# First products of each stage interleaved over several PSUM banks

## The diff under test

A function picks, for every stage, the first steps of its first chunk, and TensorE runs each such group at the place of its first member: it waits for the free banks and the weights of all members, then goes through the 8 `hn` tiles in the outer loop and through the members' products in the inner one. A group is two G steps (4 banks), three P steps (2 with a ring of 4), four VB steps, or four VO steps with g = 0. For P, the matmuls with the embedding are issued first. The steps stay where they are for all other engines, and the counts of the semaphores stay the same, with increments of 2 where one product now stands for two.

```diff
+def entry_groups(order):
+
+    groups = {}
+    ring = ALL[1]
+    for s in order:
+        if s[0] == "RING":
+            ring = s[1]
+        elif s[0] == "G" and s[4] < 2 and s[5] % 2 == 0:
+            groups.setdefault(("G",) + s[1:4], []).append(s)
+        elif s[0] == "P" and s[3] < (3 if len(ring) == 8 else 2) and s[4] % 2 == 0:
+            groups.setdefault(("P",) + s[1:3], []).append(s)
+        elif s[0] == "VB" and s[2] % 8 < 4:
+            groups.setdefault(("VB", s[1]), []).append(s)
+        elif s[0] == "VO" and s[2] % 8 < 4 and s[3] == 0:
+            groups.setdefault(("VO", s[1]), []).append(s)
+    return {g[0]: g for g in groups.values()}, {s for g in groups.values() for s in g[1:]}
...
+            first_of, rest_of = entry_groups(order)
+
+            def entry(group):
+                k = group[0][0]
+                units = []
+                for s in group:
+                    tl = weight_tiles(s)
+                    if k != "VO" or s[4] == 0:
+                        banks_free(s)
+                    for t in tl:
+                        weights(t)
+                    if k == "G":
+                        cols = slice((s[4] % 2) * 128, (s[4] % 2) * 128 + 128)
+                        units += [(A.bank[s][x], tl[x], cols) for x in range(2)]
+                    elif k == "P":
+                        tp, tj, tg = tl
+                        d = s[3]
+                        units.append((A.bank[s][0], tg, slice((d % 2) * 128, (d % 2) * 128 + 128)))
+                        pj = wtile(tj)[:, :].rearrange("p (a b) -> p a b", a=2)
+                        for q in range(2):
+                            mm(bank(A.bank[s][1]), pj[:, q, d * 128:(d + 1) * 128], w512(tp)[:, q, :], q == 0, q == 1)
+                    elif k == "VB":
+                        units.append((A.bank[s][0], tl, s[2]))
+                    elif s[4] == 0:
+                        units.append((A.bank[s][0], tl + weight_tiles(s[:4] + (1,)), s[2]))
+                s = group[0]
+                sl = slot_of(stage_of(s), s[5] if k == "G" else s[4]) if k in ("G", "P") else (s[2] // 4) % 2
+                base = N("hn", s)
+                for q in range(NKC):
+                    pe.wait_ge("hn", base + q + 1)
+                    for b, t, x in units:
+                        if k in ("G", "P"):
+                            g = mm(bank(b), w256(t)[:, q, x], HN[sl][:, q, :], q == 0, q == NKC - 1)
+                        else:
+                            g = mm(bank(b), HN[sl][:, q, (x % 4) * 128:(x % 4) * 128 + 128], w512(t[q // 4])[:, q % 4, :], q == 0, q == NKC - 1)
+                        if q == NKC - 1:
+                            g.then_inc(sems["mm"], 2 if k in ("P", "VO") else 1)
+
             for s in order:
                 k = s[0]
-                if k == "N0":
+                if s in rest_of:
+                    continue
+                if s in first_of:
+                    entry(first_of[s])
+                elif k == "N0":
```

## The program it belongs to

```python
def swiglu(h, wg, wu, wd):
    return (jax.nn.silu(h @ wg) * (h @ wu)) @ wd
...
for i in range(DEPTH):
    h = h + 0.5 * swiglu(rms_norm(h, norm_ffn_a[i]), ffn_a_wg[i], ffn_a_wu[i], ffn_a_wd[i])
    hn = rms_norm(h, norm_mix[i])
    mix = even_mixer(hn, ...) if i % 2 == 0 else odd_mixer(hn, ...)   # h @ w_in, attention, @ w_out
    h = h + mix
    h = h + 0.5 * swiglu(rms_norm(h, norm_ffn_b[i]), ffn_b_wg[i], ffn_b_wu[i], ffn_b_wd[i])
    gate = jax.nn.sigmoid(rms_norm(h, norm_ple[i]) @ ple_gate[i])
    h = h + gate * (p[i] @ ple_proj[i])
return rms_norm(h, final_norm)
```

## The kernel as it stood

| what | before |
|---|---|
| median of 3 runs | 3198.32 us (3192.34 to 3223.03) |
| the profiled execution | 3202.18 us, span of its slowest core 3200.6 us |
| spans of the 8 cores | 3183.8 to 3200.6 us |
| PE busy | 2937.4 us (92%), 14918 matmuls |
| DVE busy | 1728.1 us (54%) |
| ACT busy | 1399.4 us (44%) |
| POOL busy | 392.9 us (12%) |
| chain that ended last | PE 69%, DVE 12%, ACT 7%, DMA 4%, issue 4% |
| DMA | 341.02 MB in packets, mean 107 GB/s |

### One profiled run, no edit

The page is one execution under the profiler, slowest core; times in us unless marked ns, Lnnn a source line. Parts: engine busy times, 40 slices in busy tenths (PEclk is TensorE's granted clock), DMA queues, the critical chain, the costliest instruction groups (busy, mean ns, idle before and its releaser), DMA issues.

```text
span 3200.6 us, 39782 instructions; the slowest of 8 cores (3183.8 to 3200.6 us)
## 1 busy us (share of the span) xinstructions
PE 2937.4 (92%) x14918; PEld 1277.9 (40%) x15216; DVE 1728.1 (54%) x2683; ACT 1399.4 (44%) x1890; POOL 392.9 (12%) x712
## 2 busy tenths in 40 slices
PE   7998898979899989999888999999996999999997
PEld 2443333433334433433322444434442445544443
DVE  2215898449789988723388414561136424665116
ACT  2111365644466556667566315741110315763114
POOL 0000032111112201200100001210010001210000
PEclk9999999999999999999999999999998999999999
DMA  7458644566434334443544644544488745657443
GB/s 139 76 106 166 142 73 79 114 137 155 106 56 79 65 50 80 102 96 89 127 107 111 127 79 100 113 76 81 88 160 184 154 73 108 151 143 144 74 69 82
DMA packets 173038, 341.02 MB, mean 107 GB/s; under 512 B 63536, under 2 KB 83760, under 8 KB 172848
## 3 DMA queue, kind: packets, MB, share of 16 engines
q0 software_dynamic: 55456, 190.41, 36.1%
q1 hardware_dynamic: 117392, 148.06, 15.7%
HBM read 465.88 MB, written 62.91 MB: 165 GB/s over the span
## 4 chain that ended last, share of the span: by engine, by line
PE 69%; DVE 12%; ACT 7%; DMA 4%; issue 4%; SPq 2%; POOL 0%; DVEq 0%; ACTq 0%; POOLq 0%
PE pp L1218 69%; DVE hn L1632 2%; SPq L1972 2%; DVE t L1629 2%; ACT eX L1472 2%; DVE I L1632 1%; DMA vO<-vs 1%; DVE mk L1637 1%; DMA rope<-rope 1%; DVE stg L1730 1%; DMA qk_s<-stg 1%; ACT eO L1472 1%; DVE act L1629 1%; DVE ptmp L1629 1%; ACT L1472 1%
## 5 line engine op out<-in xcount | busy, mean ns | idle before, releaser
L1218 PE MATMUL pp<-hn,w 128*128 128x512 bf16 x7075 | 1633.2, 383 | 88.6 <-DVE hn L1632 28.7
L1218 PEld LDWEIGHTS pp<-hn,w 128*128 128x128 bf16 x7232 | 694.7, 98 | 972.8 <-issue 85.9
L1218 PE MATMUL pp<-act,w 128*128 128x512 bf16 x2707 | 641.2, 381 | 25.1 <-issue 9.8
L1629 DVE TENSOR_TENSOR act<-sg,pp 128x512 bf16<-128x512 f32 x352 | 240.3, 685 | 638.7 <-PE pp L1218 618.4
L1472 ACT ACTIVATE sg<-pp 128x512 f32<-128x512 f32 x416 | 247.2, 596 | 729.5 <-PE pp L1218 714.3
L1218 PEld LDWEIGHTS pp<-act,w 128*128 128x128 bf16 x2816 | 254.6, 98 | 340.4 <-issue 53.2
L1472 ACT ACTIVATE eX<-pp 128x1024 bf16<-128x1024 f32 (+1 forms) x270 | 254.4, 966 | 185.0 <-PE pp L1218 183.7
L1472 ACT ACTIVATE sq<-h 128x1024 bf16<-128x1024 f32 x144 | 151.5, 1056 | 415.1 <-DVE h L1632 232.0
L1632 DVE SCALAR_TENSOR_TENSOR hn<-h,gsb,rstd 128x512 bf16<-128x512 f32 x256 | 174.7, 747 | 83.2 <-ACT rstd L1472 83.2
L1632 DVE SCALAR_TENSOR_TENSOR h<-pp,h 128x512 f32<-128x512 f32 x128 | 88.2, 690 | 222.6 <-PE pp L1218 221.7
L1632 DVE SCALAR_TENSOR_TENSOR I<-rb,WI,I 128x512 f32<-128x512 f32 (+3 forms) x280 | 187.9, 671 | 21.7 <-ACT rb L1472 14.3
(11 more groups left out here) (115 smaller groups left out, 2282.5 us busy)
## 6 DMA issues: line engine op xcount, KB each, us to landing
w<-ffn_a_wg POOLq DMA_DIRECT2D x44, 512.0 KB, 7.0
w<-ffn_a_wu POOLq DMA_DIRECT2D x44, 512.0 KB, 8.7
w<-ffn_b_wg POOLq DMA_DIRECT2D x44, 512.0 KB, 6.8
w<-ffn_b_wu POOLq DMA_DIRECT2D x44, 512.0 KB, 9.3
w<-ffn_a_wd POOLq DMA_DIRECT2D x32, 512.0 KB, 7.8
hs<-h SPq DMA_DIRECT2D x32, 512.0 KB, 6.5
h<-hs SPq DMA_DIRECT2D x32, 512.0 KB, 8.9
w<-ffn_b_wd POOLq DMA_DIRECT2D x32, 512.0 KB, 7.2
```

The lines of the kernel that those rows point to most:

```text
L1218: return pe.op(eng.matmul(out, lhsT=lhsT, rhs=rhs, start=start, stop=stop))
L1629: return dve.op(eng.tensor_tensor(out=out, in0=a, in1=b, op=op))
```

## Expected

The prediction took TensorE, busy 92% of the span, as the bound. Its terms, -5 (projections) - 9 (gated inputs and start) + 10 (four-bank stages) = -4 us, led from 3198 to about 3194 us; it predicted 3193 us, range 3177 to 3210.

## Measured

The edit cost 0.7% of the run time.

The changed kernel took 3221.22 us (median of 22 runs) beside 3199.13 us for the kernel before (median of 22). The ratio is 1.007, with a 95% interval of 1.0057 to 1.0084: the change costs about 22 us.

What follows compares the result with a forecast made beforehand.

Steps and rivals of the forecast that it cites:

- What bounds the kernel: Whole kernel: TensorE, busy 92% of the span; the change can fill its 43.3 us in 54 waits for normalised tiles.
- The embedding stages and the start: Four gated inputs and the very start: roughly 2 us of tile waits each, nearly all hidden by three products, 9 us won.
- The projections: Four projection stages: 14 us of TensorE idle at entry filled, but the rope table wait absorbs part; 5 us won.
- The four-bank stages: Three feed-forward, one gated input, one value stage: the pair takes all banks, next product waits; 5 x 2 = 10 us lost.
- Feed-forward stages in mid-kernel: Feed-forward stages in mid-kernel: they find their tiles ready and win nothing.
- The way named as the strongest to a slower end: Four-bank stages: search work on VectorE makes every entry cost 6 us instead of 2, projections return nothing; +30 - 9, 3219 us.

## Afterwards

### Why the prediction was wrong

The forecast was no change, 3193 us with a range up to 3210; the kernel became 0.7% slower, 3221 us.

**Main cause.** A group keeps TensorE busy while the normalised tiles arrive, but TensorE's head start was not what the stages end on. In three of the four embedding stages the first gate product is now ready last, together with two others, and all behind it starts late: the three stages took 101.6 us instead of 91.9, 9.7 of the 14.3 us found in the stages. Of the 3.2 us in each, 1.7 are the late start and the rest is time at the lower clock. With these groups cut from three products to two, and nothing else grouped, the three stages took 92.8 us; with three, and nothing else grouped, 99.9 us. In the third projection the group frees two weight tiles early, and their loads push back the value stores that the softmax waits behind: 192.0 us instead of 186.3; with the value products grouped and those loads held until the rope tables had landed it took 185.8 us.

**What bounds the kernel: half right.** The forecast took TensorE as the bound, and its waits for tiles as what can be filled. These waits (43.3 us on the slowest core, 44.5 on core 4) are real, and 23.6 us of them went on core 4. It failed as a bound: filling them mostly moved TensorE to the next wait.

**The embedding stages and the start, forecast 9 us won: the step that failed most.** The forecast took some 2 us of waits at each entry as won. In the embedding stages they were 1.5 us and they went, but I counted TensorE's waits at the entry and not the chain of VectorE behind it. In each of these stages VectorE has ptmp (the gate times the embedding product), the sum into h and the second chunk's eight tiles to write, in that order. Timeline of core 4 before, from the first matmul of the stage:

```profile
2828.09 1.03 PE L1218 MATMUL pp<-hn,w 128*128 128x512 bf16 x4
...
2832.24 1.28 ACT L1472 ACT_TABLE_LOAD   x1 [2.02 <-PE pp L1218]
...
2834.23 0.69 DVE L1629 TENSOR_TENSOR ptmp<-sg,pp 128x512 f32<-128x512 f32 x1 [2.52 <-ACT sg L1472]
```

and after, where the stage starts at 2837.9:

```profile
2844.38 1.28 ACT L1532 ACT_TABLE_LOAD   x1 [4.17 <-PE pp L1236]
...
2846.37 0.69 DVE L1689 TENSOR_TENSOR ptmp<-sg,pp 128x512 f32<-128x512 f32 x1 [4.67 <-ACT sg L1532]
...
2862.23 1.27 PE L1236 MATMUL pp<-hn,w 128*128 128x512 bf16 x2 [2.20 <-DVE hn L1692]
```

ptmp starts 8.5 instead of 6.3 us into the stage. The norm sum of the second chunk follows the group, so the last of its tiles is written 25.0 instead of 23.2 us into it; TensorE, which gets there at about the same time as before, stands still 2.2 us for one of them instead of 0.6. With only these groups in the kernel, the granted clock and the busy times ahead of that wait and from it on were (us; busy us and number of TensorE's matmuls, its weight loads, VectorE, ScalarE and GpSimd; granted clock, DMA share, GB/s):

```profile
2823.00:2847.00 24.00, 21.06 (x95) 8.79 (x93) 15.62 (x24) 12.31 (x16) 2.76 (x4) 1.00 1.01 257
2847.00:2857.00 10.00, 8.78 (x33) 3.59 (x34) 8.50 (x14) 4.88 (x7) 0.00 (x0) 0.83 0.78 212
```

The granted clock is full (2.4 GHz) up to the wait and 0.83 on average in the 10 us from it on, so a part of them ran at the lower level, 1.2 GHz. Where the clock stayed full, such a stage took 31.9 us, against 30.2 before: the late tiles explain 1.7 of about 3 us per stage. The rest is the lower clock behind the wait, in 11 of the 12 executions of these stages on cores 4 to 7. Before, it fell in 6 of 24, at the entry. That the wait brings it about is argued from its place only.

The start, counted among the wins, lost as well. The first group asks for the weight tiles of both its members before it begins. Core 4 before,

```profile
19.38 11.26 PE L1218 MATMUL pp<-hn,w 128*128 128x512 bf16 x32 [2.93 <-DVE hn L1632]
```

and after:

```profile
21.69 8.75 PE L1236 MATMUL pp<-hn,w 128*128 128x512 bf16 x32 [6.54 <-DMA w<-ffn_a_wu]
```

As a mean over the cores the first gate product begins at 22.2 instead of 18.5 us (22.1 with the feed-forward products alone grouped), and the first down product of that stage 2.1 us late.

**The projections, forecast 5 us won: wrong in sign.** The forecast saw that the wait for the rope table would absorb most of the win, and that held, but it absorbed all of it: the four projections took 529.7 us, 6.3 more than before, although 3.9 us went at the first entry. What it missed is that earlier products also issue transfers earlier. In the first projection the median rope load took 15.4 us before (issues: KB each, us to landing),

```profile
rope<-rope SPq DMA_DIRECT2D x2, 512.0 KB, 15.4
```

and 21.3 us after:

```profile
rope<-rope SPq DMA_DIRECT2D x2, 512.0 KB, 21.3
```

The loads come from GpSimd and the stores from SyncE. By the Trainium skill (DMA: Bandwidth & Descriptors, "Issuing engines are not separate DMA queues") transfers started by different engines run on the same 16 DMA engines and interleave; the third projection agrees, where holding GpSimd's loads cut ScalarE's wait for SyncE's stores from 7.3 to 0.7 us.

**The four-bank stages, forecast 2 us lost in each of five: size right in two, mechanism right in one.** The forecast said that a pair that takes all four banks makes the next product or norm sum wait for ScalarE and VectorE. In the feed-forward block behind the first embedding stage that happened: the pair waits 3.65 us until VectorE has freed all four banks, where its first member alone waited 1.11 us for two, the norm sum behind it waits 1.2 us for ScalarE, and the stretch up to the first down product lost 2.9 us. The feed-forward block behind the first output projection lost 2.4 us, but to search products that used to run between the two members and now queue behind both. The third such block became 3.0 us shorter, for reasons not looked into. In the embedding stage with four banks a group of two gates, alone in the kernel, cost nothing (50.3 against 50.6 us). The count was off too: two value stages have the short ring, not one, so there are six such entries.

**Feed-forward stages in mid-kernel, forecast to find their tiles ready and win nothing: wrong for one.** The one behind the second embedding stage began before its tiles were there and became 4.9 us shorter (166.3 against 171.2 us), as it did with the feed-forward products alone grouped. Together the eight stages won 3.4 us.

The way named as the strongest to a slower end, 3219 us, came near the time, but its reason, 6 us lost at each entry with four banks, did not happen, so that it came near is luck. About 6 of the 22 us, the difference between the medians of all runs and the traced cores, are not explained.

### What to carry to other kernels

Idle time at the entry of a stage is worth filling only if the first result still leaves at the same moment: group at most as many products as fit until the last input tile arrives, and keep the order of what other engines wait for. Even that won nothing here, since the stage ends on another engine's chain. A group that asks for all its weights and banks at once waits for the last of them. Where the transfer queues are full, look at what an earlier product sets free: a prefetch that nobody needs yet can delay a store or a table that somebody waits for. Measure whole stages from step to step, since the waits of one engine only say where it stood.

### What the runs showed that was not expected

- Holding four weight loads until the rope tables have landed shortened the second projection from 140.0 to 128.2 us with no other change to the kernel. For the whole kernel the ratio was 0.998 (0.9958 to 1.0002), not clear of no change. The stage can be that short without the hold: it took 128.1 us on one core of eight with the embedding gates alone grouped, and 129.3 to 142.0 us with the feed-forward products alone grouped. What decides between the two lengths is not shown.
- A switch of ScalarE's table costs the load and no more here: load at 2844.38, the next sg at 2845.67, 1.29 us. The Trainium skill (ScalarE: Activation LUTs, "What ACT_TABLE_LOAD costs") has 1283 ns for the load, which agrees, and about 2.66 us with a drain for each switch, which these traces do not show; the measurement decides.
- In the embedding stages a wait of 2.2 us on TensorE was followed by a lower granted clock in most executions: 11 of 12 with all groups, 16 of 24 with two gate products grouped and nothing else. Such a stage took 1.1 to 2.8 us longer than at full clock. With no group the clock fell in 6 of 24, at the entry, for 1.7 us.
